# Pairing the last two down tiles and requesting weights earlier in an eight-core encoder trunk

**Trace summary.** One profiled execution on the slowest core, in us unless ns is written; L12 is line 12 of the kernel. 1 busy time (PEld: TensorE's weight loads), 2 busy tenths in 40 slices (PEclk: granted clock), 3 DMA queues, 4 the chain that ended last, 5 costly groups with the idle time before them and its releaser, 6 DMA issues.

```text
span 2687.0 us, 44779 instructions; the slowest of 8 cores (2664.8 to 2687.0 us)
## 1 busy us (share of the span) xinstructions
PE 2628.8 (98%) x14372; PEld 1404.4 (52%) x14544; DVE 1858.2 (69%) x1991; ACT 1327.0 (49%) x2239; POOL 1215.8 (45%) x1773
## 2 busy tenths in 40 slices
PE   7999889999999999999999999999999999999998
PEld 4554334665555444566465544456546554445653
DVE  6988654775588875577468887457747888746764
ACT  6775432553466543355256754245426665424542
POOL 6874332442567443344266644234426754424431
PEclk9999999999999999999999999999999999999999
DMA  9879966844835886774483688486456476938432
GB/s 215 167 152 144 147 120 147 159 68 111 165 95 135 166 166 123 151 130 72 114 180 95 136 166 167 108 178 97 71 139 142 118 169 137 171 91 173 72 71 88
DMA packets 221365, 356.97 MB, mean 133 GB/s; under 512 B 141584, under 2 KB 142736, under 8 KB 221136
## 3 DMA queue, kind: packets, MB, share of 16 engines
q0 software_dynamic: 45504, 164.12, 37.2%
q1 hardware_dynamic: 175488, 189.71, 28.5%
q10 hardware_dynamic: 144, 0.26, 0.0%
HBM read 415.79 MB, written 69.84 MB: 181 GB/s over the span
## 4 chain that ended last, share of the span: by engine, by line
PE 88%; SPq 4%; DVE 3%; DMA 2%; issue 2%; POOL 1%; ACT 1%; DVEq 0%; POOLq 0%; ACTq 0%
PE psum_all L708 24%; PE psum_all L652 22%; PE psum_all L687 18%; PE psum_all L578 14%; PE psum_all L624 7%; SPq L1542 2%; DMA sb_sm<-sb_hs 2%; SPq L1523 1%; PE psum_all L648 1%; PE psum_all L591 0%; PE psum_all L599 0%; PE psum_all L601 0%; DVE sb_hs L1011 0%; DVE sb_r L1112 0%; DVE sb_r L1080 0%
## 5 line engine op out<-in xcount | busy, mean ns | idle before, releaser
L1404 POOL TENSOR_TENSOR sb_r<-sb_r 128x1024 bf16<-128x1024 f32 (+1 forms) x176 | 426.7, 2424 | 699.6 <-DVE sb_r L1156 389.7
L708 PE MATMUL psum_all<-sb_h,sb_w 128*128 128x366 bf16 x4224 | 656.5, 317 | 0.0
L687 PE MATMUL psum_all<-sb_h,sb_w 128*128 128x512 bf16 x2760 | 615.5, 381 | 19.6 <-DVE sb_r L1145 9.5
L652 PE MATMUL psum_all<-sb_w,sb_r 128*128 128x512 bf16 x2713 | 595.8, 379 | 3.5 <-issue 0.6
L708 PEld LDWEIGHTS psum_all<-sb_h,sb_w 128*128 128x128 bf16 x4224 | 408.6, 97 | 247.8
L578 PE MATMUL psum_all<-sb_h,sb_w 128*128 128x364 bf16 (+3 forms) x3072 | 489.8, 313 | 5.8 <-DVE sb_r L1102 2.9
L687 PEld LDWEIGHTS psum_all<-sb_h,sb_w 128*128 128x128 bf16 x2816 | 275.7, 98 | 353.3 <-issue 27.5
L652 PEld LDWEIGHTS psum_all<-sb_w,sb_r 128*128 128x128 bf16 x2772 | 270.9, 98 | 327.2 <-issue 1.6
L578 PEld LDWEIGHTS psum_all<-sb_h,sb_w 128*128 128x128 bf16 x3072 | 298.9, 98 | 174.3 <-issue 11.9
L1152 DVE SCALAR_TENSOR_TENSOR sb_r<-psum_all,sb_vec,sb_r 128x1092 f32<-128x1092 f32 (+2 forms) x224 | 244.4, 1109 | 147.4 <-ACT sb_r L917 147.3
L900 ACT ACTIVATE sb_r<-psum_all,sb_vec 128x1024 f32<-128x1024 f32 x176 | 195.5, 1112 | 256.6 <-PE psum_all L687 251.7
(11 more groups left out here) (96 smaller groups left out, 2258.9 us busy)
## 6 DMA issues: line engine op xcount, KB each, us to landing
sb_w<-wts POOLq DMA_DIRECT2D x312, 512.0 KB, 9.1
res<-sb_x SPq DMA_DIRECT2D x112, 512.0 KB, 3.7
sb_x<-res SPq DMA_DIRECT2D x112, 512.0 KB, 5.4
sb_x<-xp SPq DMA_DIRECT2D x32, 512.0 KB, 9.3
sb_g<-gains SPq DMA_DIRECT2D x16, 512.0 KB, 8.3
yp<-sb_x SPq DMA_DIRECT2D x15, 512.0 KB, 2.9
sb_h<-sb_hs SPq DMA_TRANSPOSE x120, 3.4
res<-sb_x SPq DMA_DIRECT2D x7, 256.0 KB, 4.9
```

Source lines behind the costliest of these rows:

```text
L652: m = pe.i.matmul(bank(2 * k + hf, 0, 512, p), src[kt].ap(a - base, a - base + p), w.ap(c0, c0 + 512), start=kt == 0, stop=kt == NPAIR - 1)
L687: m = pe.i.matmul(bank(ua_pair[l, i, t_] * 2 + c, 0, 512), w.ap(c0, c0 + 128), hv[kt].ap(512 * c, 512 * c + 512), start=kt == 0, stop=kt = ...
L708: m = pe.i.matmul(bank(k, 0, CB + 2), w.ap(c0, c0 + 128), hv[kt].ap(a - 2, a + CB), start=kt == 0, stop=kt == KT - 1)
L1404: pool.i.tensor_tensor(dst, b_r[:, g:g + n], b_r[:, v:v + n], ALU.mult).then_inc(P_GATE.h, P_GATE.up((l, blk, i)))
```

**Old kernel.**

| | us |
|---|---|
| three timed runs | 2681.94, 3051.22, 2989.86 (median 2989.86) |
| profiled execution, its own time | 2688.91 |
| profiled execution, span of the slowest core | 2687.0 |
| spans of the eight cores | 2664.8 to 2687.0 |
| TensorE busy, slowest core | 2628.8 (98%) |
| VectorE, ScalarE, GpSimd busy | 1858.2 (69%), 1327.0 (49%), 1215.8 (45%) |
| DMA, mean of the span | 133 GB/s |

**Computes.**

```python
def layer(x, ...):                       # D_MODEL 1024, D_FF 2816, four layers
    h = rmsnorm(x, g_pre_mix)
    z = h @ w_in                         # [v_pool | B | C | u], 512 columns each
    pooled, new_pool = multiscale_pool(v, pool_buf, offset)       # windows 2, 4, 8, 16
    ya = einsum(pooled, pool_mix) * pool_scale
    conv_out, new_conv = causal_dwconv(C * u, conv_buf, conv_w)
    yb = B * conv_out
    mix = concat(head_rmsnorm(ya), head_rmsnorm(yb)) @ w_out
    x = x + rmsnorm(mix, g_post_mix)
    h = rmsnorm(x, g_pre_ffn)
    up, new_ffn = causal_dwconv(h @ w_up, ffn_buf, ffn_conv_w)    # (T, 2 * 2816), width 3
    f = (silu(up[..., :D_FF]) * up[..., D_FF:]) @ w_down
    x = x + rmsnorm(f, g_post_ffn)
    return x, new_pool, new_conv, new_ffn
```

**Patch.** The last two down tiles of a block are computed together: for each weight unit both tiles are multiplied, and the unit is given back after both (`down_two`; in the last layer block b keeps the old way). The norms of these two tiles move behind them: in block a to up pairs 0 to 2 of block b, in block b to parts 3 to 6 of the next layer's mixing stage. One output tile (11) moves from the mixing stage to the start of the up stage, which adds one turn of the bank pairs there. Weights are requested in twos from part 20 on, and the first unit of all once tile 0 of x has arrived. The sample's copy moves from up pair 15 to after down tile 3. The input tiles 6 to 16 of layer 0 are normed one part earlier. Context lines are cut.

```diff
-MIX_STEPS = [(12, 13, 14, 15, 16, 17, 18, 19, 20, 21, 22, 23)] + [(10, 11, 12, 13, 14, 15, 16, 17, 19, 20, 22, 23)] * 3
-NMIX = 12
-UP_STEPS = {1: 12, 3: 13, 5: 14, 7: 15, 9: 16}
+MIX_STEPS = [(12, 13, 14, 15, 16, 17, 18, 19, 20, 21, 23)] + [(10, 11, 12, 13, 14, 15, 16, 17, 19, 20, 23)] * 3
+NMIX = 11
+UP_STEPS = {0: 11, 1: 12, 3: 13, 5: 14, 7: 15, 9: 16}
 O_FREED = 10
-UP_TWO = (12, 13, 14, 15, 16, 17, 18, 19)
-UP_POSTS = {0: (11,), 2: (12,), 4: (13,), 6: (14,), 8: (15,), 10: (16,)}
-UP_NORMS = {0: (10,), 1: (11,), 3: (12,), 5: (13,), 7: (14,), 9: (15,), 11: (16,)}
+UP_TWO = (10, 11, 12, 13)
+UP_POSTS = {0: (10,), 1: (11,), 2: (12,), 4: (13,), 6: (14,), 8: (15,), 10: (16,)}
+UP_NORMS = {0: (9,), 1: (10,), 2: (11,), 3: (12,), 5: (13,), 7: (14,), 9: (15,), 11: (16,)}
...
-INIT_STEPS = {4: (6,), 5: (7,), 6: (8,), 7: (9,), 8: (10,), 9: (11,), 10: (12,), 11: (13,), 12: (14,), 13: (15, 16)}
+INIT_STEPS = {3: (6,), 4: (7,), 5: (8,), 6: (9,), 7: (10,), 8: (11,), 9: (12,), 10: (13,), 11: (14,), 12: (15, 16)}
...
-    return [(l - 1, "d", 15)] if p == 5 else []
+    return [(l - 1, "d", DB_TILES[p - 6])] if p in (4, 5) else []
...
                     release[q] = (O_MM, u)
+
+            def down_two(us, ks):
+
+                l = us[0][0]
+                blk, src, base = ("a", act_a, 0) if us[0][2] < 8 else ("b", act_b, HB)
+                for u, k in zip(us, ks):
+                    pairs_of[u] = k
+                    own(2 * k, D_POST, u)
+                    own(2 * k + 1, D_POST, u)
+                for ui in range(NPAIR // 2):
+                    q = unit_no(l, "d" + blk, ui)
+                    pe.wait_ge(W_IN[W_SLOT[q]], q)
+                    w = wslot[W_SLOT[q]]
+                    for u, k in zip(us, ks):
+                        a, p = tile_col(u[2])
+                        for kt in (2 * ui, 2 * ui + 1):
+                            pe.wait_ge(P_GATE, (l, blk, kt))
+                            for hf in range(2):
+                                c0 = kt % 2 * D + hf * 512
+                                m = pe.i.matmul(bank(2 * k + hf, 0, 512), src[kt].ap(a - base, a - base + p),
+                                                w.ap(c0, c0 + 512), start=kt == 0, stop=kt == NPAIR - 1)
+                        if ui == NPAIR // 2 - 1:
+                            m.then_inc(O_MM.h, O_MM.up(u))
+                            release[q] = (O_MM, u)
+                        elif u == us[1]:
+                            m.then_inc(D_UNIT.h, D_UNIT.up(q))
+                            release[q] = (D_UNIT, q)
             def last_product(u, k):
...
+                down_two([(l, "d", t) for t in DA_TILES[-2:]], [UP_PAIRS[(turn_of + k) % 4] for k in range(2)])
                 for i in range(NPAIR):
                     up_product_b(l, i, 0)
                     up_product_b(l, i, 1)
-                for t, k in zip(DB_TILES, DB_PAIRS):
-                    if (l, "d", t) == LAST:
-                        last_product(LAST, k)
-                    else:
-                        down_product((l, "d", t), k, t == DB_TILES[-1])
+                for t, k in zip(DB_TILES[:-2], DB_PAIRS):
+                    down_product((l, "d", t), k, False)
+                if l + 1 < L:
+                    down_two([(l, "d", t) for t in DB_TILES[-2:]], DB_PAIRS[-2:])
+                else:
+                    down_product((l, "d", DB_TILES[-2]), DB_PAIRS[-2], False)
+                    last_product(LAST, DB_PAIRS[-1])
         ua_pair = {}
...
                         squares_pre(u)
                     up_taps_a(l, i, 1)
                     silu(l, "a", i)
-                    if i == SAMPLE_PAIR:
-                        sample_in((l, "o", 16))
-                for t in DA_TILES[:-1]:
+                for t in DA_TILES[:-2]:
                     squares_post((l, "d", t))
                     squares_pre((l, "d", t))
+                    if t == SAMPLE_TILE:
+                        sample_in((l, "o", 16))
+                squares_post((l, "d", DA_TILES[-2]))
                 squares_post((l, "d", DA_TILES[-1]))
                 for i in range(NPAIR):
-                    up_taps_b(l, i, 0)
-                    if i == 0:
-                        squares_pre((l, "d", DA_TILES[-1]))
-                    up_taps_b(l, i, 1)
+                    for t_ in range(2):
+                        up_taps_b(l, i, t_)
+                        if i == 1:
+                            squares_pre((l, "d", DA_TILES[t_ - 2]))
                     silu(l, "b", i)
-                for t in DB_TILES[:-1]:
+                for t in DB_TILES[:-2]:
                     squares_post((l, "d", t))
                     squares_pre((l, "d", t))
+                squares_post((l, "d", DB_TILES[-2]))
+                if l == L - 1:
+                    squares_pre((l, "d", DB_TILES[-2]))
                 squares_post((l, "d", DB_TILES[-1]))
             last_squares_pre(LAST)
             last_scale(LAST)
...
                                         ALU.mult).then_inc(D_VEC.h, D_VEC.up(l))
                     dve.wait_ge(D_VEC, l)
                 for p in range(NPART):
-                    if p == 22:
-                        head_norm(l, p - 3, 1)
-                        head_norm(l, p - 3, 0)
                     if p:
                         older_taps(l, p - 1)
                         conv_gate(l, p - 1)
                         pooling(l, p - 1)
-                    if p >= 3 and p != 22:
+                    if p >= 3:
                         head_norm(l, p - 3, 1)
                         head_norm(l, p - 3, 0)
                     if p:
                         for u in out_tile(l, p - 1):
                             post_gain(u)
                     gated_u(l, p)
-                    if l and p == 1:
-                        residual((l - 1, "d", DB_TILES[-1]))
+                    if l and p in (3, 4):
+                        residual((l - 1, "d", DB_TILES[p - 5]))
                     if p:
                         for u in out_tile(l, p - 1):
                             residual(u)
...
                         dve.wait_ge(*turned((l, "o", 7)))
                         dve.i.tensor_copy(h3[:, :, HB - 2:HB],
                                           h3[:, :, 1022:1024]).then_inc(D_HALO.h, D_HALO.up(l))
-                for t in DA_TILES[:-1]:
+                for t in DA_TILES[:-2]:
                     post_gain((l, "d", t))
                     residual((l, "d", t))
                     pre_norm((l, "d", t))
+                post_gain((l, "d", DA_TILES[-2]))
                 post_gain((l, "d", DA_TILES[-1]))
-                residual((l, "d", DA_TILES[-1]))
                 for i in range(NPAIR):
-                    up_older_taps_b(l, i, 0)
-                    if i == 0:
-                        pre_norm((l, "d", DA_TILES[-1]))
-                    up_older_taps_b(l, i, 1)
-                for t in DB_TILES[:-1]:
+                    for t_ in range(2):
+                        up_older_taps_b(l, i, t_)
+                        if i == 0:
+                            residual((l, "d", DA_TILES[t_ - 2]))
+                        if i == 2:
+                            pre_norm((l, "d", DA_TILES[t_ - 2]))
+                for t in DB_TILES[:-2]:
                     post_gain((l, "d", t))
                     residual((l, "d", t))
                     pre_norm((l, "d", t))
+                post_gain((l, "d", DB_TILES[-2]))
+                if l == L - 1:
+                    residual((l, "d", DB_TILES[-2]))
+                    pre_norm((l, "d", DB_TILES[-2]))
                 post_gain((l, "d", DB_TILES[-1]))
             residual((L - 1, "d", DB_TILES[-1]))
             last_norm((L - 1, "d", DB_TILES[-1]))
...
             pool.i.affine_select(ida, ida, [[1, 128]], ALU.is_equal, 0.0, base=0,
                                  channel_multiplier=-1).then_inc(P_ID.h, P_ID.up(0))
             pool.wait_ge(D_INIT, 0)
+            pool.wait_ge(X_IN[0], ("i", 0, 0))
+            weights(1)
             root(("i", 0, 0), "pre")
-            pool.wait_ge(X_IN[1], ("i", 0, 1))
-            weights(2)
-            for t in range(1, 4):
-                root(("i", 0, t), "pre")
+            root(("i", 0, 1), "pre")
+            pool.wait_ge(X_IN[2], ("i", 0, 2))
+            weights(1)
+            root(("i", 0, 2), "pre")
+            root(("i", 0, 3), "pre")
             pool_history(0, 0)
             conv_history(0, 0)
             root(("i", 0, 4), "pre")
...
                         conv_history(l, p + 1)
                     if l == 0 and 4 <= p < 8:
                         weights(1)
-                    if p > 20:
-                        weights(1)
+                    if p >= 20:
+                        weights(2)
                 for u in out_squares(l, NPART - 1):
                     root(u, "pre")
-                weights(1)
                 for i in range(NPAIR):
                     if i == 1 and l + 1 < L:
```

(45 more changed lines are left out.)

**Forecast.** TensorE, busy for 98% of the slowest span, was taken as the bound. Core 0's 2664.8 us plus 13 (new wait) plus 4 (VectorE) gave 2681.8 us of span, plus 2 for the rest: 2684 us, range 2666 to 2702.

**Outcome.** Slower: a run takes 0.88% more time than it did.

| | before | changed |
|---|---|---|
| median time, us (19 runs each, side by side) | 2695.38 | 2705.08 |
| lowest time, us | 2667.8 | 2696.81 |
| ratio of the times, disturbed runs left out | | 1.0088, interval 1.0054 to 1.0122 |
| profiled execution, us | 2688.91 | 2708.77 |
| spans of its eight cores, us | 2664.8 to 2687.0 | 2689.4 to 2707.0 |

The change makes the kernel slower by 0.9%. The medians in the first row hold all runs, some of them slowed by a lower clock on half of the chip, so the ratio and the medians of the spans are what to compare. (The before spans of the last row are 160 readings taken beside the first experiments, the changed ones 104 of the runs above.)

A forecast was written before the change was run, and what follows sets the result against it.

The forecast's parts named there:

- the 2664.8 us of an undisturbed core: Core 0's span in the kernel before, taken as the lower bound of what the slowest core can reach.
- The new wait at the border: First product of up stage b waits for down tile 7's squares and gain product: 3.3 us, four times, 13 us.
- The early weight requests: Layer 0's up stage: requesting four units earlier, with the moved copy, removes most of 22 us on a disturbed core.
- VectorE in the mixing stage: Layers 1 to 3: a residual and a norm more on VectorE cost 1.3 us of wait per layer, 4 us.
- Pairing the tiles: At the borders of the paired down tiles: wins nothing, since no weight wait stands there.

The follow-up runs named there:

- the first experiments: Changed kernel with other bank pairs, 2672.35 us; kernel before with pair shifted, 2684.55; changed kernel with start put back, 2686.1; with both put back, 2669.9.

**Why the prediction was wrong on the outcome and right on its largest term.**

The main cause of the slower time is a PSUM bank pair. The output tile moved into the up stage adds one turn to the cycle of pairs, so the last down tile of block a stands in banks 6 and 7, which the next stage's first product wants. TensorE waited 13.3 us for it, 3.3 us at each of four borders, and its granted clock fell to 0.50 behind these stops (on core 0 behind three of the four, on the other seven cores behind all). With other pairs for these tiles and nothing else changed the median span of a core fell by 20.7 us (2693.05 to 2672.35), of the 27.6 us that the change cost (2665.5 before). The same shift of the pairs made alone in the kernel before cost 19.1 us, without any pairing of tiles.

The forecast was 2684 us for the slowest core, 2666 to 2702 and a little faster than before; the median was 2705.08 us, and the change made the kernel slower by 0.9%. What failed are the steps that the sum put at nothing or counted as a gain. It took the 2664.8 us of an undisturbed core as what the slowest core would reach thanks to the earlier weight requests, and added 17 us: 13 for the new wait and 4 for VectorE. It added nothing for the clock behind each stop and nothing for the new start. The typical core lost 27.6 us instead, and the slowest core lay another 9 us above it (2702.2 against 2693.05, medians of spans).

Point by point:

- **The new wait at the border, forecast 13 us: right.** The trace shows 13.3 us, and the mechanism (the bank pair of tile 7, its squares and gain pass) is what the two runs isolate. That the size is so close is partly luck: the forecast put 2.8 us on one tile and 0.5 us on the tile ahead of it. With the pairs shifted in the kernel before, one tile alone cost 3.06 us, and the second tile added 0.26 us to that (3.32).
- **The clock behind the wait: not in the sum, 7.4 us (20.7 - 13.3).** Depending on the core, the four up stages b together took 5.7 to 7.9 us longer than in the kernel before, where each takes 164.0 us. On core 0 it was 5.7 us, of which 0.8 us are not the clock's: with the pairs mended the stage took 164.19 us there in every layer. The forecast counted the stop and not what follows it. In the kernel before with the pairs shifted the wait was 12.2 us and the loss 19.1 us. The trace of the kernel before already had such a price in it: its core 4 waited some 17 us more than its core 0, its span was 22.2 us longer, and its granted clock was 0.50 in the 3 us behind each of the two long waits.
- **The start: named by the diff, priced at nothing, and measured at 2.5 to 7 us.** Asking ScalarE for the squares of input tile 6 one part earlier made it stand 4.77 us before a tile that had not landed, and TensorE waited 4.7 us behind it. Putting the start back gave 7.0 us from the changed kernel and 2.5 us once the pairs were mended. The early first weight unit alone changed the span by 0.25 us.
- **The early weight requests, forecast to help a disturbed core: in the one comparison that separates them they cost time.** This is the step that moved the forecast to the faster side of 2689. With pairs and start mended, putting the requests back gave another 7.4 us on the median core (2669.9 to 2662.5) and 18.9 us on the slowest (2682.7 to 2663.8, medians), and drew the cores together (a tenth of them at 2680 or more with early requests, nine in ten at 2663.4 or less without). With the early requests, loads of weight units and transposes slowed each other in the mixing stage's last parts: 24.6 us to landing for the transposes of core 0 instead of 7.4 between 160 and 205 us, and five of eight cores waited up to 7.6 us for a turned tile; without the requests none did. In the changed kernel itself only core 4 waited for one (7.4 us), and no run put the requests back there alone, so what they cost in it is not shown. Nor is it settled whether they helped a disturbed core where the change was measured: the kernel before had a median of 2685.5 us in its twelve times below 2710 us there, some 18 us over what its typical span gives, and the changed kernel had its slowest core 9 us above the typical one. In the runs of the kernel before beside the experiments the slowest core lay only 1.6 us above the typical one (2667.1 against 2665.5), so there was little to help.
- **VectorE in the mixing stage, forecast 4 us of new waits: not there.** In layers 1 to 3 TensorE's waits on VectorE's gate pass and on ScalarE's copy in that stage were 2.8 us before and 2.6 us after, on core 0. With the pairs, the start and the requests put back, and the moved norms, the moved output tile, the paired tiles with their requests in the down stages and the moved copy kept, the kernel ran at 2662.5 us against 2665.4 of the kernel before beside it: the rest of the change wins 3 us on a core. On core 0 one layer (from up stage b to up stage b) took 656.6 us there and 657.4 in the kernel before. Its ratio, 0.9971, reaches to 1.0003, so that gain is not shown for the time of the slowest core. Which of the kept parts gives it was not run.
- **Pairing the tiles, forecast to win nothing: not separated.** It shares those 3 us with the other kept parts.

The sum on the median core, in the order in which the parts were put back: 20.7 (pairs) + 2.5 (start) + 7.4 (requests) - 3.0 (the rest) = 27.6 us, the measured loss. The shares of the last two causes depend on the order, since the start gave 7.0 us when it was put back first, and the requests were put back only last.

**What to carry to other kernels.**

When a change adds or removes one turn in a cycle of buffers, follow the cycle to the end of the stage and see which buffer meets the next stage's first user; here that single turn cost 19 to 21 us in a kernel whose TensorE is busy for 98% of the time. Price a stop of TensorE with what its clock costs behind it, here half as much again as the stop (12.2 us of waits, 19.1 us of span). Before you request data earlier for the sake of one late core, look at what shares the DMA engines in that stretch; the transfers that the next stage cannot do without may be the ones that pay.

**What the runs showed of the hardware that was not expected.**

- Stops of 3.1 to 3.3 us brought the granted clock from 1.00 to 0.50 before they ended, and behind a stop of 3.32 us it was 0.50 for another 3 us. But on core 0 of the changed kernel in layer 0 it stayed at 1.00 through a stop of 3.32 us and behind it, while on core 1, at the same border of the same execution, a stop of 3.33 us was followed by 0.50 for over 5 us. In the kernel before with shifted pairs a stop of 3.06 us at that border brought the clock down on core 0 as well. How long a stop is does not settle by itself whether it costs clock.
- With three more units of 512 KB within 45 us the transposes on core 0 took 24.6 us to landing instead of 7.4, and the cores of one execution drew apart: spans of 2663.6 to 2674.0 us, against 2661.0 to 2663.9 with the requests put back. With another start the same eight units left core 0's transposes at 5.5 us. So it is how these transfers fall together in time, and not their number alone, that made the transposes late; which moment decides was not run.
